# Attention values of a hybrid decoder layer: turned by 16 VectorE block transposes instead of by TensorE

### What is the reference?

```python
h = rms_norm(x, norm_w)
proj = jnp.einsum("btd,dc->btc", h, w_in)          # every stripe: 2048 x 128 per head
... gdn_qkv, gdn_z, gdn_b, gdn_a, moba_qkv, moba_z, gates = split(proj)
oa = gated_delta_rule(...)                          # branch A, 8 heads
qb, kb, vb = split(moba_qkv)                        # branch B, 8 heads
qb, kb = rope(rms_norm(qb)), rope(rms_norm(kb))
p = softmax(causal(qb @ kb.T * d ** -0.5))          # 512 tokens: every past block is selected
ob = (p @ vb) * silu(moba_z)
merged = sigmoid(g_a) * (oa @ w_out_gdn) + sigmoid(g_b) * (ob @ w_out_moba)
x = x + merged @ w_o
```

### What was edited?

The four transposes of `bv` on TensorE, the copy by ScalarE before them and the copy by VectorE behind them go away. Instead VectorE, as soon as window 6 is done, reads PJ[0] and writes `vT` with 16 transposes of 32 partitions x 128 elements (each turns four blocks of 32x32), between `o_lo_` and `b_norm(h, 1)`. The last of them counts up `win_evac` in place of ScalarE's copy; ScalarE's copy of window 7 waits for it, so that the counts come in order. `pTs`, `pv` and the softmax take the waits that the change needs.

```diff
-            def bvTs(h):                                   # TensorE
-                pe.wait_ge(s["win_evac"], NW * h + 7)
-                pe.wait_ge(s["b_ln"], 2 * h + 2)
-                turn(A2, bv).then_inc(s["bvT_mm"], 1)
...
             def pTs(h, t):
                 pe.wait_ge(s["s_norm"], 4 * h + t + 1)
                 if t == 0:
-                    pe.wait_ge(s["bvT"], h + 1)
+                    pe.wait_ge(s["b_ln"], 2 * h + 2)
...
             def pv(h):
                 pe.wait_ge(s["pT"], 4 * h + 4)
+                pe.wait_ge(s["win_evac"], NW * h + 7)
...
                     kk(h)
-                    bvTs(p)
                     scores(p, 0)
...
-                if h is last:
-                    win(7, 1, 4)
-                    bvTs(h)
-                    win(7, 4, 16)
-                else:
-                    win(7, 1, 16)
+                win(7, 1, 16)
...
-                    elif name == "bv":                     # ScalarE, evac
-                        act.wait_ge(s["pT_mm"], 4 * h)
-
+                if name == "bz":
+                    act.wait_ge(s["win_evac"], NW * h + 7)
                 act.activation(dest[name], PJ[w % 2][:], ACT.Copy).then_inc(s["win_evac"], 1)
...
                 if t >= 2:                                 # ScalarE, softmax
                     act.wait_ge(s["pT_mm"], 4 * h + t - 1)
-                elif t == 0:
-                    act.wait_ge(s["bvT_mm"], h + 1)
...
                 gnorm_sq(h)
-                evac(h, 6)
                 gnorm(h)
...
-            def bvTs(h):                                   # VectorE
-                dve.wait_ge(s["bvT_mm"], h + 1)
+            def bv_turned(h):
+
+                dve.wait_ge(s["win_done"], NW * h + 7)
+                dve.wait_ge(s["win_evac"], NW * h + 6)
                 dve.wait_ge(s["pv_mm"], h)
-                dve.tensor_copy(vT[:], A2[:]).then_inc(s["bvT"], 1)
+                v, w = q4(vT), q4(PJ[0])
+                quarter = [slice(i * P // 4, (i + 1) * P // 4) for i in range(4)]
+                for i in quarter:
+                    for j in quarter:
+                        mm = dve.transpose(v[j, :, i], w[i, :, j])
+                mm.then_inc(s["win_evac"], 1)
...
                 norm(h, 1)
                 if p is not None:
-                    bvTs(p)
                     softmax_norm(p, 0)
...
                 o_lo_(h)
+                bv_turned(h)
                 b_norm(h, 1)
                 gnorm(h)
                 if h is last:
                     op_lo(0)
-                    bvTs(h)
                 else:
                     split(n + 8, 0)
```

More of the change, by code:

```diff
@@ L204 @@
  zclamp zsig zs
- b_sq b_hi b_lo b_ss b_ln b_rn b_n b_cos b_sinlo b_sinhi b_rope bvT_mm bvT
+ b_sq b_hi b_lo b_ss b_ln b_rn b_n b_cos b_sinlo b_sinhi b_rope
  qk_hi qk_lo s_mm s_mask s_max s_nmax s_exp s_rec s_norm pT_mm pT pv_mm ob ob_out
```

### What does the profiler show before the change?

One profiled execution on the slowest core, in us unless ns is written; L12 is line 12 of the kernel. 1 busy time (PEld: TensorE's weight loads), 2 busy tenths in 40 slices (PEclk: granted clock), 3 DMA queues, 4 the chain that ended last, 5 costly groups with the idle time before them and its releaser, 6 DMA issues. The chain is left out here.

```text
span 1572.6 us, 20499 instructions
## 1 busy us (share of the span) xinstructions
PE 1546.5 (98%) x7639; PEld 1285.2 (82%) x7639; DVE 1105.2 (70%) x1363; ACT 781.2 (50%) x1031; POOL 186.8 (12%) x181
## 2 busy tenths in 40 slices
PE   6999999999999999999999999999999999999999
PEld 5888888888888888888888888888888877887787
DVE  6665755755746756656658879867677999978864
ACT  6434535434435344345345347656464865555542
POOL 4202001001001001011020011010110111102020
PEclk9999999999999999999999999999999999999999
DMA  8314315124224233233244347576657788878883
GB/s 272 88 35 127 81 39 149 53 77 110 67 73 127 60 79 101 60 87 96 58 111 110 115 171 222 196 195 232 146 177 199 228 249 238 235 222 175 220 183 58
DMA packets 198047, 217.02 MB, mean 138 GB/s; under 512 B 7843, under 2 KB 140198, under 8 KB 196902
## 3 DMA queue, kind: packets, MB, share of 16 engines
q1 hardware_dynamic: 177030, 162.73, 35.1%
q0 software_dynamic: 20960, 53.52, 14.9%
HBM read 191.03 MB, written 29.39 MB: 140 GB/s over the span
## 5 line engine op out<-in xcount | busy, mean ns | idle before, releaser
L823 PE MATMUL bank<-h_hi_r,w_hi 128*128 128x512 f32 x1008 | 408.4, 405 | 0.0
L827 PE MATMUL bank<-h_hi_r,w_raw_r 128*128 128x512 f32 x1008 | 395.2, 392 | 0.0
L825 PE MATMUL bank<-h_lo_r,w_hi 128*128 128x512 f32 x1008 | 393.5, 390 | 0.0
L2282 DVE TENSOR_TENSOR ring_lo<-operands,ring_hi 128x1024 fp32r<-128x1024 f32 x224 | 272.0, 1223 | 112.9 <-ACT ring_hi L1634 112.1
L1634 ACT ACTIVATE ring_hi<-operands 128x1024 fp32r<-128x1024 f32 x224 | 235.3, 1059 | 212.8 <-PE bank L1274 162.5
L827 PEld LDWEIGHTS bank<-h_hi_r,w_raw_r 128*128 128x128 f32 x1008 | 189.2, 188 | 42.1
L823 PEld LDWEIGHTS bank<-h_hi_r,w_hi 128*128 128x128 f32 x1008 | 189.7, 188 | 35.6
L825 PEld LDWEIGHTS bank<-h_lo_r,w_hi 128*128 128x128 f32 x1008 | 189.9, 188 | 34.9
L1270 PE MATMUL bank<-ring_hi,h_hi_r 128*128 128x512 f32 x480 | 190.1, 396 | 1.3 <-issue 1.3
L1272 PE MATMUL bank<-ring_lo,h_hi_r 128*128 128x512 f32 x480 | 188.8, 393 | 0.0
L1791 DVE TENSOR_TENSOR w_raw_r<-w_raw,w_hi 128x2048 fp32r<-128x2048 f32 x64 | 153.6, 2401 | 36.7 <-ACT w_hi L1330 35.5
(11 more groups left out here) (331 smaller groups left out, 2146.1 us busy)
## 6 DMA issues: line engine op xcount, KB each, us to landing
w_raw<-in_w_in_dram SPq DMA_DIRECT2D x64, 1024.0 KB, 6.2
operands<-in_w_in_dram SPq DMA_DIRECT2D x64, 512.0 KB, 4.9
operands<-in_w_o_dram SPq DMA_DIRECT2D x32, 512.0 KB, 5.1
operands<-in_w_in_dram POOLq DMA_DIRECT2D x16, 512.0 KB, 8.5
gates<-e_block POOLq DMA_DIRECT2D x16, 512.0 KB, 5.3
operands<-in_w_out_gdn_dram SPq DMA_DIRECT2D x16, 512.0 KB, 5.4
operands<-gates SPq DMA_DIRECT2D x16, 512.0 KB, 6.7
operands<-in_w_out_moba_dram SPq DMA_DIRECT2D x16, 512.0 KB, 5.7
```

The lines of the kernel that those rows point to most:

```text
L823: pe.matmul(PJ[slot % 2][:], w_hi[slot % 2][:, c], h_hi[:, k, :], start=(k == 0), stop=False, skip_group_check=True)
L825: pe.matmul(PJ[slot % 2][:], w_hi[slot % 2][:, c], h_lo[:, k, :], start=False, stop=False, skip_group_check=True)
L827: mm = pe.matmul(PJ[slot % 2][:], w_lo[slot][:, c], h_hi[:, k, :], start=False, stop=(k == KT - 1), skip_group_check=True)
L2282: dve.tensor_tensor(ring_lo[:, n % RINGS, :], operand(q, p, j), ring_hi[:, n % RINGS, :].bitcast(F32), ALU.subtract).then_inc(s["op_lo"], 1)
```

### How fast was the old version?

| | |
|---|---|
| time, median of 3 runs | 1577.43 us (1575.35 to 1577.81) |
| the profiled execution: its own time / span of its trace | 1574.21 us / 1572.6 us |
| PE busy | 1546.5 us, 98% of the span |
| DVE busy | 1105.2 us, 70% |
| ACT busy | 781.2 us, 50% |
| POOL busy | 186.8 us, 12% |
| granted TensorE clock | full in all 40 slices |

### What was predicted before the run?

TensorE, busy 98% of the span, was taken to bound the kernel. 1577.4 us less 3.2 for the transposes leaving it, plus 1.2 of waiting at seven borders between heads, gave about 1575.4 us, range 1572.0 to 1585.0.

### Did it help?

The edit cost 0.85% of the run time.

The kernel became slower: 1590.3 us median of 6 runs (1589.56 to 1590.71) against 1577.4 us (1574.6 to 1577.97, 6 runs); ratio 1.0085, 95% interval 1.0072 to 1.0098. The profiled execution took 1590.29 us with a span of 1588.7 us. The span grew by 16.1 us where the medians differ by 12.9, because the profiled execution of before, 1574.21 us, was quicker than each of its six timed runs.

What follows compares the result with a forecast made beforehand.

Steps and rivals of the forecast that it cites:

- What leaves TensorE is worth about 3.2 us: Four transposes leaving TensorE in each of eight heads: 0.35 to 0.45 us per head, about 3.2 us less.
- The split of the next head's weights is the place where the added work can hurt, with a slack of 3.7 us: VectorE's weight split before the next head's first window: ends at 254.84, window begins at 258.58, slack 3.7 us.
- A block transpose of 32 partitions x 128 elements holds VectorE 0.22 us: Each new VectorE transpose: 0.29 us duration less 0.08 overlap, estimated 0.22 us; 3.5 us for 16.
- The way by which the kernel could become slower: At 0.32 us per transpose, TensorE waits 1.5 us at seven borders: 1584.7 us; slower by over 0.2%, chance 0.28.
- The last head has more room, thanks to the products behind it: Last head: the strip of products behind it gives VectorE's added work more room; no cost was put on it.
- the 3.6 that were forecast: VectorE's added time per head ahead of the split: 3.5 us for 16 transposes plus 0.1 for the bank wait.

### Why was the prediction wrong?

The main cause of the 12.9 us by which the kernel became slower: the 16 block transposes do not overlap on VectorE, since each writes another quarter of the partitions than the one before it. They start 0.325 us apart and hold VectorE 5.20 us per head, ahead of the weight split that the next head's first window waits for. That split used to end 3.7 us before its window, and now ends 1.7 us after the moment at which TensorE could have begun that window (a window is one projection, 48 matmuls; the split writes the low part of its weights). In the pair of traces the seven borders between heads lose 13.9 us and head 7 another 2.6, and the transposes that left TensorE give 2.6 back. With the split moved ahead of the work behind the transposes, and VectorE doing the same, the kernel took 1579.55 us instead of 1590.3 and all seven waits at the borders vanished. With four transposes of full height (0.91 us, blocks not exchanged between partitions) it took 1572.47 us, under the kernel before, which took 1576.85 beside these two.

The prediction's steps, one by one:

- *What leaves TensorE is worth about 3.2 us.* Right. In heads 1 to 6 the window that held the four transposes became 0.44 us shorter, and with the VectorE part cut to 0.91 us the heads ended 3.07 us earlier than before.
- *The split of the next head's weights is the place where the added work can hurt, with a slack of 3.7 us.* Right: 11.8 us of the 13.0 us of new waits are waits for it, at the seven borders.
- *A block transpose of 32 partitions x 128 elements holds VectorE 0.22 us.* This is the step that failed. It took an instruction's duration of 0.29 us and subtracted an overlap of 0.08 us with the next one. The duration was nearly right, 0.312 in the median, but there was no overlap: the transposes start 0.325 us apart. The overlap had been read where a full-height transpose is followed by an instruction of all 128 partitions. The new ones each write another quarter of the partitions than the one before. Where 16 such transposes kept the quarter for four in a row, they came 0.22 us apart on average within a quarter, as forecast, and about 0.28 at a change, 3.73 us in all, and the kernel took 1578.6 us in one run each, whether the result moved to other partitions or not. Reading SBUF instead of the bank left them 0.316 apart and the kernel at 1588.85 us.

The Trainium skill, page "VectorE: DVE Perf Modes", section "Two Vector instructions with no wait between them", has this as a rule: a Vector instruction whose input or output starts in another group of 32 partitions than the last one in that memory is held until the earlier ones have finished. The runs agree with it for the output (0.325 us apart against 0.22 on average).

The trace of the kernel before had a hint: two instructions on VectorE, the first reading the upper half of the partitions and writing the lower, the second the other way round, and behind them two on all 128 partitions:

```profile
248.07 0.69 DVE L1977 TENSOR_TENSOR pt<-pt,cossin 64x512 f32<-64x512 f32 x1
248.78 1.68 DVE L1978 TENSOR_TENSOR pt<-pt,cossin 64x512 f32<-64x512 f32 x1
250.55 0.69 DVE L1982 TENSOR_TENSOR q_rope<-q_rope,pt 128x512 f32<-128x512 f32 x1
251.16 0.75 DVE L1944 SCALAR_TENSOR_TENSOR work<-bank,chan,out_norm 128x512 f32<-128x512 f32 x1
```

The second starts 0.71 us after the first, whose duration is 0.69: no overlap. The fourth starts 0.61 us after the third, which has the same duration. (Why the second lasts 1.68 us was not followed.)

- *The way by which the kernel could become slower: at 0.32 us per transpose the split comes 5.2 us later, TensorE waits 1.5 us at each of seven borders, and the time is 1584.7 us.* This is the case that came, and it was still 5.6 us short. The split came 5.47 us later, a start behind a wait needs 0.14 us more and the stream 0.11 to 0.18 us to be back in step, so a border cost 1.98 us on average and not 1.5: 3.4 us over seven. The other part is head 7, the next point.
- *The last head has more room, thanks to the products behind it.* This put the cost in head 7 at nothing, and that step failed too. Nearly right for its end: the first of those products waits 0.64 us, which takes back the gain there and costs 0.28. But inside head 7 VectorE also forms sums and differences of blocks for the products behind the heads and has next to no idle time (busy 11.99 of the 12.20 us of window 1), so the delay that it carries in is not worked off. The split of head 7's window 2 used to end 2.2 us ahead of that window (839.89 against 842.11); now the window waits for it, and small products in window 2 wait as well, 2.6 us together. The split and the matmul that it released:

```profile
852.63 2.28 DVE L1777 TENSOR_TENSOR w_raw_r<-w_raw,w_hi 128x2048 fp32r<-128x2048 f32 x1
```

```profile
854.97 0.50 PE L823 MATMUL bank<-h_hi_r,w_hi 128*128 128x512 f32 x1 [1.16 <-DVE w_raw_r L1777]
```

With the borders cured by the earlier split, this wait grew to 3.0 us, and windows 1 and 2 of head 7 lasted 4.5 us longer than in the kernel before: that kernel still took 2.7 us more than the kernel before (1579.55 against 1576.85). And with the 16 transposes held to 3.73 us, close to the 3.6 that were forecast, head 7 alone lost 2.7 us and the kernel took 1578.62 us against 1578.12 beside it, one run each. So even at the forecast price of a transpose the kernel would not have become 2 us faster.

### What carries over to other kernels?

Price a row of small VectorE instructions by rows that change partitions in the same way: here transposes that wrote another group of 32 partitions each time paid their whole duration, while those that stayed in one overlapped. Before work moves onto an engine that is off the critical path, find which of its later instructions releases the bounding engine, and compare the added time with that slack at every border, the crowded stretches included. Where the slack does not suffice, the order can be changed: putting the releasing instruction first cut the loss here from 12.9 to 2.7 us with the same work, each against the kernel before timed beside it.

### What did the hardware show that was not expected?

A pause of TensorE was followed by a lower clock. Behind the 3.0 us wait in head 7 (the kernel with the split put ahead), the granted clock fell from full to 0.50, the lower of the two levels, 1.2 GHz, and the matmuls started 0.43 us apart instead of 0.23 until about 847 us. Busy times by stretch, the granted clock (PEclk) behind them:

```profile
core 0: us, PE busy (x) PEld busy (x) DVE busy (x) ACT busy (x) POOL busy (x), PEclk, DMA share, GB/s
840.00:842.00 2.00, 0.62 (x3) 0.19 (x1) 1.93 (x4) 0.56 (x1) 0.00 (x0) 1.00 0.07 9
842.00:844.00 2.00, 0.34 (x1) 0.34 (x2) 2.00 (x2) 1.33 (x3) 0.00 (x0) 0.95 0.97 218
844.00:846.00 2.00, 2.00 (x6) 1.54 (x6) 1.71 (x3) 1.67 (x4) 0.36 (x1) 0.50 0.99 294
846.00:848.00 2.00, 2.00 (x8) 1.59 (x7) 1.97 (x4) 1.89 (x2) 0.17 (x1) 0.70 0.66 260
848.00:850.00 2.00, 2.00 (x11) 1.64 (x10) 1.93 (x3) 1.32 (x2) 0.00 (x0) 1.00 0.05 14
```

The waits of 1.7 us at the borders of the changed kernel left the clock at full. So did the busy DMA engines of this stretch by themselves: in the changed kernel their share was 0.93 to 1.15 behind the wait of 1.2 us in the same place (855 to 859 us), at full clock.

The slow stretch did not show in the length of its window: from its first matmul to that of the next window, window 2 of head 7 lasted 16.51 us here (843.66 to 860.17) and 16.53 in the changed kernel (854.97 to 871.50) at full clock. There TensorE was idle three times inside the window, 0.87 us in all; here, behind the slow start, not once. So no loss of time from the lower clock is visible here: the stream was slow where it would otherwise have waited for VectorE.
